# The last token group of a decoder step: cut at output block 3 into 278 and 136 columns instead of at block 6 into 207 and 207, squares summed on TensorE, another store buffer, and new scheduling priorities

**Trace summary.** One profiled execution on the slowest core, in us unless ns is written; L12 is line 12 of the kernel. 1 busy time (PEld: TensorE's weight loads), 2 busy tenths in 40 slices (PEclk: granted clock), 3 DMA queues, 4 the chain that ended last, 5 costly groups with the idle time before them and its releaser, 6 DMA issues.

```text
span 1561.7 us, 26950 instructions; the slowest of 8 cores (1551.6 to 1561.7 us)
## 1 busy us (share of the span) xinstructions
PE 1530.1 (98%) x8817; PEld 851.1 (54%) x8817; DVE 801.8 (51%) x1422; ACT 753.2 (48%) x1272; POOL 247.6 (16%) x470
## 2 busy tenths in 40 slices
PE   8999999999999999999999999999999999999994
PEld 5555555555555555555555555555555555555553
DVE  3412028887676665821208631155667887661114
ACT  3311236688755677522125431255686788541232
POOL 1001011001111111111011121221222111112220
PEclk9999999999999999999999999999999999999997
DMA  9898686956868764888876964654566555555554
GB/s 200 211 204 189 140 212 172 216 127 170 205 160 215 218 198 137 196 184 177 193 187 186 308 220 170 208 195 146 188 227 219 182 185 186 196 171 192 187 175 102
DMA packets 82281, 294.88 MB, mean 189 GB/s; under 512 B 9696, under 2 KB 11872, under 8 KB 82144
## 3 DMA queue, kind: packets, MB, share of 16 engines
q0 software_dynamic: 60704, 223.12, 56.4%
q1 hardware_dynamic: 21440, 70.02, 12.4%
HBM read 284.76 MB, written 64.45 MB: 224 GB/s over the span
## 4 chain that ended last, share of the span: by engine, by line
PE 91%; DMA 4%; DVE 2%; issue 1%; ACT 1%; DVEq 0%; POOL 0%; ACTq 0%; POOLq 0%; SPq 0%
PE P L661 91%; DMA wring<-wall 2%; DMA xs<-xin 1%; DVE fp L693 1%; DMA wsc<-wring 1%; ACT fp L675 0%; DVE fp L679 0%; DVE big L679 0%; DVE hy L679 0%; DMA wring<-wsc 0%; DVE fp L698 0%; DVE xs L679 0%; ACT L675 0%; ACT qp L675 0%; DVEq L1182 0%
## 5 line engine op out<-in xcount | busy, mean ns | idle before, releaser
L661 PE MATMUL P<-hy,wring 128*128 128x414 bf16 (+5 forms) x6080 | 1093.6, 338 | 5.3 <-DMA wring<-wall 1.8
L661 PEld LDWEIGHTS P<-hy,wring 128*128 128x128 bf16 x6080 | 589.6, 97 | 485.4 <-issue 10.8
L675 ACT ACTIVATE fp<-P 128x414 f32<-128x414 f32 (+4 forms) x531 | 269.6, 514 | 644.6 <-PE P L661 622.6
L661 PE MATMUL P<-big,wring 128*128 128x414 bf16 (+4 forms) x2444 | 439.8, 335 | 0.0
L679 DVE TENSOR_TENSOR big<-P,fp 128x414 bf16<-128x414 f32 (+3 forms) x260 | 152.1, 588 | 402.5 <-PE P L661 393.2
L661 PEld LDWEIGHTS P<-big,wring 128*128 128x128 bf16 x2444 | 236.9, 97 | 185.5 <-issue 0.4
L734 POOL DMA_DIRECT2D wring<-wsc x344 | 182.9, 532 | 762.3 <-PE P L661 758.7
L679 DVE TENSOR_TENSOR fp<-fp 128x414 f32<-128x414 f32 (+4 forms) x215 | 122.8, 573 | 190.9 <-ACT fp L675 181.9
L675 ACT ACT_TABLE_LOAD x106 | 136.0, 1283 | 30.1 <-PE P L661 24.1
L734 POOL DMA_DIRECT2D wring<-wall x117 | 61.9, 533 | 503.3 <-PE P L661 428.4
L693 DVE SCALAR_TENSOR_TENSOR fp<-P,par_sb,fp 128x418 f32<-128x418 f32 (+3 forms) x120 | 77.3, 645 | 25.1 <-ACT fp L675 16.9
(11 more groups left out here) (46 smaller groups left out, 409.6 us busy)
## 6 DMA issues: line engine op xcount, KB each, us to landing
wring<-wsc POOLq DMA_DIRECT2D x244, 512.0 KB, 4.4
wring<-wall POOLq DMA_DIRECT2D x83, 512.0 KB, 9.6
wsc<-wring SPq DMA_DIRECT2D x83, 512.0 KB, 8.6
wring<-wsc POOLq DMA_DIRECT2D x96, 352.0 KB, 3.8
wring<-wall POOLq DMA_DIRECT2D x32, 352.0 KB, 6.8
wsc<-wring SPq DMA_DIRECT2D x32, 352.0 KB, 5.3
xs<-xin SPq DMA_DIRECT2D x4, 828.0 KB, 8.3
xs<-xin SPq DMA_DIRECT2D x2, 836.0 KB, 6.9
```

The costliest lines, as they stand in the source:

```text
L661: ins = e.matmul(o, ev(lhs_list[k]), ev(rhs_list[k]), start=(start and k == 0), stop=(stop and k == nk - 1))
L675: return S.op("act", lambda e: e.activation(out=ev(out), in_=ev(in_), func=func, **kw), reads, writes, dur, tbl=TBL.get(func), prio=prio)
```

**Starting point.**

| what | us |
|---|---|
| time, median of 3 runs (lowest, highest) | 1564.82 (1563.73, 1567.3) |
| span of the profiled execution, slowest core (core 2) | 1561.7 |
| spans of the 8 cores | 1551.6 to 1561.7 |
| PE busy (share of the span) | 1530.1 (98%) |
| DVE busy | 801.8 (51%) |
| ACT busy | 753.2 (48%) |
| POOL busy | 247.6 (16%) |

**Task.**

```python
def _swiglu(x, w_gate, w_up, w_down):
    return (jax.nn.silu(x @ w_gate) * (x @ w_up)) @ w_down

def _layer(x, buf_a, buf_b, h0, p):
    x = x + 0.5 * _rmsnorm(_swiglu(_rmsnorm(x, p['g_ffn1_pre']), p['w_ffn1_gate'], p['w_ffn1_up'], p['w_ffn1_down']), p['g_ffn1_post'])
    m, nba, nbb, hl = _mixer(_rmsnorm(x, p['g_mix_pre']), buf_a, buf_b, h0, p)
    x = x + _rmsnorm(m, p['g_mix_post'])
    x = x + 0.5 * _rmsnorm(_swiglu(_rmsnorm(x, p['g_ffn2_pre']), p['w_ffn2_gate'], p['w_ffn2_up'], p['w_ffn2_down']), p['g_ffn2_post'])
    return x, nba, nbb, hl
```

**Modification.**

- `TAIL_OC` 6 becomes 3 and `TAIL_A` 207 becomes 278: blocks 0 to 2 of the last stream take 414 columns; blocks 3 to 7 take columns 0 to 277 first, then 278 to 413.
- The squares of blocks 0 to 2 are added on VectorE into one bfloat16 tile (`early`). Those of blocks 3 to 7 are no longer added on VectorE: one matmul with `ones` for each block and each part adds them into the sum in PSUM.
- `last_norm` writes its result to `O32[2]`, the space of stream 2's hidden activations, in the order in which it is stored, and stores it from there: four blocks to a store, two stores to a part. Before, it wrote in place in `xs` and stored four blocks, two and two.
- The scheduler's formula for a matmul is `n / 2400 + 0.0026` us, without a lower bound.
- All 117 entries of LAGS, of the four rows of STARTS and of the four rows of ENDS are new, and so are the offsets in CLASSES, so that the order of all queues is another.

```diff
-TAIL_OC = 6
-TAIL_A = 207
+TAIL_AHEAD = 0.0
+TAIL_OC = 3
+TAIL_A = 278
...
-CLASSES = {"first": (0, -211.48),
-           "load": (0, 167.70),
-           "out": (0, -15.15),
-           "post": (1, 79.74),
-           "pre": (1, -848.12),
-           "weights": (0, -224.75),
-           "work": (0, 307.35)}
+CLASSES = {"first": (0, -468.93),
+           "load": (0, 775.3),
+           "out": (0, 50.03),
+           "post": (1, -34.03),
+           "pre": (1, -1280.95),
+           "weights": (0, 18.18),
+           "work": (0, 309.2)}
...
+        OUT_S = 2
...
-            dur = nk * (max(n / 2400.0, 0.095 if n > 128 else 0.0) + 0.0018)
+            dur = nk * (n / 2400.0 + 0.0026)
...
         def last_norm(st, acc, a, b):
...
+            ov = O32[OUT_S][:, KC * a:KC * b].rearrange("p (k t) -> p k t", t=m)
             events = []
-            for k0, nk, steps in ((0, 4, 1), (4, 4, 2)):
-                src = y32[s][:, k0:k0 + nk, a:b]
-                res = [r for k in range(k0, k0 + nk) for r in R_y32(k, s)] + [("half", a, k0)]
-                tt(src, src, spread(rv[0:m], nk), ALU.mult, nk * m, res + [rv], [("half", a, k0)])
-                for k1 in range(k0, k0 + nk, nk // steps):
-                    k2 = k1 + nk // steps
-                    yv = xv[:, k1:k2, o + a:o + b]
-                    tt(yv, yv, y32[s][:, k1:k2, a:b], ALU.add, (k2 - k1) * m,
-                       [("half", a, k0)] + [R_xs(st, k) for k in range(k1, k2)], [("o32", a, k1)])
-                    base = st.out0 * KC + KC * a + k1 * m
-                    dst = yout[:, base:base + (k2 - k1) * m].rearrange("p (k t) -> p k t", t=m)
-                    events.append(S.dma("sp", lambda e, dst=dst, yv=yv: e.dma_start(out=dst, in_=yv),
-                                        [("o32", a, k1)], [], (k2 - k1) * m * 512, stall=0.013))
+            for k0 in (0, 4):
+                step = 2 if a == 0 else 4
+                for k in range(k0, k0 + 4, step):
+                    src, ks = y32[s][:, k:k + step, a:b], range(k, k + step)
+                    res = [r for kk in ks for r in R_y32(kk, s)]
+                    tt(src, src, spread(rv[0:m], step), ALU.mult, step * m, res + [rv], [("half", a, k)])
+                    tt(ov[:, k:k + step, :], xv[:, k:k + step, o + a:o + b], src, ALU.add, step * m,
+                       [("half", a, k)] + [R_xs(st, kk) for kk in ks] + ([("outfree",)] if a or k else []),
+                       [("o32", a, k, "last")] + ([] if a or k else [("outfree",)] + [R_hid(i, OUT_S) for i in range(HC)]))
+                base = KC * a + k0 * m
+                events.append(S.dma("sp", lambda e, base=base: e.dma_start(
+                    out=yout[:, st.out0 * KC + base:st.out0 * KC + base + 4 * m], in_=O32[OUT_S][:, base:base + 4 * m]),
+                    [("o32", a, k, "last") for k in range(k0, k0 + 4, step)], [], 4 * m * 512, stall=0.013))
...
         def evac_last(st, pY, a, b, oc, sqs, sums):
...
-            sq = newq() if oc == KC - 1 else newf()
+            sq = newq()
...
-            if oc < KC - 2:
-                tt(sqs[0][a:b], sqs[0][a:b], sq[0:m], ALU.add, m, [sqs[0], sq], [sqs[0]])
-                return None
-            if oc == KC - 2:
-                sb_ = newq()
-                tt(sb_[0:m], sqs[0][a:b], sq[0:m], ALU.add, m, [sqs[0], sq], [sb_])
+            if oc == TAIL_OC:
                 sums[a] = newp()
-                sq = sb_
-            mm_group(sums[a][0:m], m, [ones[:, :]], [sq[0:m]], [sq, "ones"], [sums[a]], start=(oc == KC - 2),
-                     stop=(oc == KC - 1))
+                mm_group(sums[a][0:m], m, [ones[:, :]], [sqs[1][a:b]], [sqs[1], "ones"], [sums[a]], stop=False)
+            mm_group(sums[a][0:m], m, [ones[:, :]], [sq[0:m]], [sq, "ones"], [sums[a]], start=False, stop=(oc == KC - 1))
             return sums[a]
...
-            if oc < KC - 1:
+            if oc < (TAIL_OC if early else KC) - 1:
                 tt(sqs[0][0:m], sqs[0][0:m], sq[0:m], ALU.add, m, [sqs[0], sq], [sqs[0]])
+                return None
+            if early:
+                sqs.append(newq())
+                tt(sqs[1][0:m], sqs[0][0:m], sq[0:m], ALU.add, m, [sqs[0], sq], [sqs[1]])
                 return None
```

More of the change, by code:

```diff
@@ L890, in dn_last, with evac @@
             return evac_last(st, pY, a, b, oc, sqs, sums) if h == 1 else None
-        def evac(st, pY, m, oc, dst32, dst_res, gain_col, sqs, half=False):
+        def evac(st, pY, m, oc, dst32, dst_res, gain_col, sqs, half=False, early=False):
             s = st.s
@@ L925, in gu, with dn @@
                 act(cst[:, 2:3], cst[:, 0:1], AF.Ln, 1, [R_hid(hc, s), "cst"], ["warm"])
-        def dn(st, h, pY, oc, w, o, ghalf, sqs):
+        def dn(st, h, pY, oc, w, o, ghalf, sqs, early=False):
             s = st.s
@@ L935, in dn @@
                 return None
-            return evac(st, pY, m, oc, y32, R_y32, dcol(ghalf, oc), sqs)
+            return evac(st, pY, m, oc, y32, R_y32, dcol(ghalf, oc), sqs, early=early)
         def ma_groups(st, j, h, w):
@@ L1082, in work @@
                     return
-                acc = at(g, u, "work", st, dn, st, half, held[i], which, w, o, 3 if first_ffn else 4, sqs[i])
+                acc = at(g, u, "work", st, dn, st, half, held[i], which, w, o, 3 if first_ffn else 4, sqs[i],
+                         st.last and not first_ffn)
                 if idx == 15 and first_ffn:
```

**After the run.** The kernel now needs 0.82% less time.

The changed kernel took 1552.97 and 1553.33 us. Against the kernel before the ratio is 0.9918, 95% interval 0.9893 to 0.9942: 12.8 us less, by the interval 9 to 17. (In two more executions the cores of one die had a granted clock of 0.84 to 0.89 and took 1753 and 1808 us; no comparison here uses such executions.)

What follows compares the result with a forecast made beforehand. TensorE was taken to bound the kernel until its last weight matmuls end at 1541.50 us. The 20.2 us after them become 2.0 + 2.6 + 4.0 = 8.6, saving 11.6; less 1.5 for TensorE leaves 10: 1555 us, range 1549 to 1562.

Steps and rivals of the forecast that it cites:

- Only the 136-column part is left when TensorE ends: End of the kernel: when the weight matmuls end, only the 136-column part is left, where before both halves finished in 20.2 us.
- The tail is 2.0 us for the sum and scale, 2.6 for VectorE, 4.0 for the last store, 8.6 in all: After the last weight matmuls: sum, logarithm and exponential 2.0 us, VectorE 2.6, last 272 KB store with issue 4.0; 8.6 together.
- It saves 11.6 us: End of the kernel: the time behind the last weight matmuls falls from 20.2 to 8.6 us, saving 11.6.
- The 278-column part needs 5.4 us of VectorE and fits under the short matmuls: Last stream: VectorE's 5.4 us on the 278-column part fit under TensorE's 110 matmuls of 136 columns.
- TensorE pays 1.5 us, since a short matmul isn't held up by its weight load: Last stream: 278 and 136 columns cost little more than 414, eight more summing matmuls below 1 us; 1.5 us for both.
- The new priorities bring nothing, 4 us either way: All queues: the new order was taken as no change, with 4 us either way; idle time in the mixers' stage 3.2 us.
- The feared waits of TensorE in the mixers' stage: Strongest way to a slower end: TensorE waits there or for weights by 15 us, 1570 us; slower by over 0.2%: 0.06.
- the old stores' landing time: End of the kernel before: 207 KB stores in short pieces land in median 8.2 us, against 3.5 for 828 KB from contiguous buffer.

**Why the prediction was right.**

The prediction was 1555 us, range 1549 to 1562; the kernel took 1552.97 and 1553.33. The main cause of the gain is the time between the last weight matmul and the end of the program, called the tail here: on the mean of the eight cores it fell from 18.6 to 7.3 us, by 11.3. Of this, 6.6 us lie before VectorE's last operation ends and 4.8 behind it, in the stores. With the new tail and the old priorities the kernel took 1553.2 to 1555.8 us, 0.9935 of the time before; with everything it took 0.9918, and the intervals overlap.

Point by point:

- *Only the 136-column part is left when TensorE ends.* Nearly: of the first part VectorE still had 1.9 us to do, but that cost only 0.3. The three parts of the change that make it so each carry about 3 us: with the old cut the time behind the weight matmuls was 3.5 us longer, with the squares added on VectorE 2.8, with the store put back in place in `xs` 3.0. These add up to 9.3 of the 11.3; undoing two at once was not tried. They are readings of the tail, each from one profiled execution. By the total time only the kernel with the old cut can be told from the whole change, and just so (0.9943 to 0.9975 against 0.9893 to 0.9942).
- *The tail is 2.0 us for the sum and scale, 2.6 for VectorE, 4.0 for the last store, 8.6 in all.* On core 3 it was 1.84 (1544.14 to 1545.98), 3.0 and 2.4, and 7.3 in all. The store was mis-sized: 272 KB landed in 2.1 us, where the prediction took the 3.5 of 828 KB and an issue.
- *It saves 11.6 us.* 12.9 from the slowest core of one kernel to that of the other, 11.3 on the mean.
- *The 278-column part needs 5.4 us of VectorE and fits under the short matmuls.* Not quite: it took 6.2 us (1539.88 to 1546.06) and ended 1.9 us behind the last weight matmul. This hardly cost anything, since the second part's scale was ready only 0.3 us sooner. With the halves of 207 and the cut at block 6 it cost more: the first half then began 1.1 us ahead of TensorE's end and took 5.0 us.
- *TensorE pays 1.5 us, since a short matmul isn't held up by its weight load.* The rate is right: from 1538.59 to 1539.95, 22 matmuls of 136 columns and one with `ones` took 1.36 us, 0.059 each, as the 128-column ones of the head had (2.39 / 40 = 0.060). The end of the weight matmuls came 0.7 us later on the mean, which the scatter of the cores hides. In the Trainium skill, the page "TensorE: Matmul & The Clock Gate", section "Back-to-back issue gap", gives about 81 ns for sustained matmuls of 128 columns with weight loads; this case's trace doesn't agree, and the 0.059 us decides.
- *The new priorities bring nothing, 4 us either way.* Half right. Alone on the old tail they brought 3.3 us (1.7 to 5.0). About half of it shows at the end: another order of the last blocks let VectorE finish 7.7 instead of 11.4 us behind TensorE, and the slow stores took 2.3 us of that back. The rest would be an earlier end of the weight matmuls, 1.5 us on the mean, which the scatter of the cores hides. On the new tail no gain from the priorities can be measured. The feared waits of TensorE in the mixers' stage didn't come: on the slowest core it was busy for 87.66 of 90 us, before for 86.77.

One thing the prediction put too simply: it set the old stores' landing time, 8.2 us on core 2, beside the 3.5 of a long run, as if each store stood alone and every core were the same. The six stores overlapped (on core 2 they were issued within 6.7 us and took 7.7 to 8.2 each), and their time differs by core and by kernel. From the first issue to the end of the program the 1.70 MB in pieces of 828 bytes needed 14.8 to 15.9 us on cores 0 to 3 and 11.3 to 12.2 on cores 4 to 7; with the new priorities alone, where VectorE started 3.7 us sooner, it was 15.3 to 16.9 on all eight. From a contiguous buffer, with cut and order of the old kernel, it was 9.2 to 9.7 us, and the end came 2.8 us behind VectorE's, instead of 7.2.

**What to carry to other kernels.**

At the end of a kernel that one engine bounds, ask how much is left to normalise and store when that engine stops, and cut the last piece so that the larger part is through the other engines by then and the smaller one is as short as its matmuls stay efficient. Look for additions that tie both parts together in one chain on the engine that also finishes them; a spare matmul can take them. Store from a layout that is one run on each partition, and change the steps together: here, with stores in short pieces, VectorE's end 3.7 us sooner made the tail only 1.4 us shorter.

**What the runs showed of the hardware.**

- How long stores in short pieces held up the end differed from core to core and from kernel to kernel. In the kernel before, the end came 8.6 to 9.8 us behind VectorE's on cores 0 to 3 and 5.2 to 6.1 us on cores 4 to 7; in the changed kernel with stores in place from `xs`, 5.8 to 8.7 and 3.5 to 5.2. With the new priorities alone the dies no longer differed so: 9.1 to 9.4 and 9.1 to 10.7. With one run on each partition it was 2.4 to 3.2 us on every core of all five kernels that store so. What makes the short pieces slow on one core and less so on another was not tried, nor whether the stores of other cores at the same time play a part.
- Pieces of 828 bytes were far from the rate of longer runs. On core 7 of the kernel with the new priorities alone, the DMA engines moved 353 GB/s in the slice of 0.4 us in which the first store began, and then, busy all the time, 125 GB/s on the mean from 1546 to 1556 us. On core 3 of the old kernel with only the new buffer and store, runs of 3312 bytes on each partition reached 397 to 446 GB/s at the height of each of the four stores. In the Trainium skill, the page "DMA: Bandwidth & Descriptors", section "Specifications", names 512 bytes as the least transfer for full rate; for these stores, with all eight cores running, that was not enough, and the measurement decides.
- A weight load of 128 columns hid under a matmul of 136 columns: 0.059 us for the pair, against 0.060 for 128 columns with `ones`.
